# The turning of x inside the sparse projections, four weight tiles taken by token group

**Profile.** One profiled execution on the slowest core, in us unless ns is written; L12 is line 12 of the kernel. 1 busy time (PEld: TensorE's weight loads), 2 busy tenths in 40 slices (PEclk: granted clock), 3 DMA queues, 4 the chain that ended last, 5 costly groups with the idle time before them and its releaser, 6 DMA issues.

```text
span 2858.4 us, 48812 instructions; the slowest of 8 cores (2836.3 to 2858.4 us)
## 1 busy us (share of the span) xinstructions
PE 2520.2 (88%) x16544; PEld 1270.5 (44%) x16544; DVE 1264.0 (44%) x2696; ACT 1168.0 (41%) x1482; POOL 789.4 (28%) x1429
## 2 busy tenths in 40 slices
PE   4977789888899899999978777898888998999998
PEld 2445454444444444444435454444444443444443
DVE  4754544234456512222685636433444564122227
ACT  2358791366613511011534697615664144110112
POOL 1144431123203610010641444202331055001018
PEclk9969899989999999999999798999999999999999
DMA  9520003510133162051674000035002134223212
GB/s 183 67 31 2 2 2 40 71 20 9 12 74 82 50 79 37 1 78 23 154 146 60 13 2 2 5 41 82 9 9 72 11 89 70 37 30 48 38 15 118
DMA packets 177759, 136.94 MB, mean 48 GB/s; under 512 B 89328, under 2 KB 162288, under 8 KB 177008
## 3 DMA queue, kind: packets, MB, share of 16 engines
q0 software_dynamic: 159024, 70.24, 21.0%
q1 hardware_dynamic: 18496, 63.59, 7.0%
HBM read 183.57 MB, written 16.78 MB: 70 GB/s over the span
## 4 chain that ended last, share of the span: by engine, by line
PE 68%; DVE 12%; ACT 10%; issue 6%; DMA 2%; POOL 1%; DVEq 1%; ACTq 0%; POOLq 0%; SPq 0%
PE ps L547 12%; PE ps L1596 11%; PE ps L1565 10%; PE ps L1570 10%; ACT PT L907 7%; PE ps L1175 4%; PE ps L1161 4%; PE ps L842 3%; PE ps L1479 2%; PE ps L1145 2%; PE ps L1078 2%; PE ps L1357 2%; PE ps L1365 2%; DVE ac L1282 1%; DMA xf<-x 1%
## 5 line engine op out<-in xcount | busy, mean ns | idle before, releaser
L907 ACT ACTIVATE PT<-ps 128x1024 bf16<-128x1024 f32 (+1 forms) x496 | 438.2, 934 | 114.7 <-PE ps L842 111.2
L1610 ACT ACTIVATE sgt<-ps 128x512 bf16<-128x512 f32 x176 | 105.3, 598 | 631.2 <-PE ps L1565 631.2
L1218 ACT ACTIVATE DT<-ps 128x1024 bf16<-128x1024 f32 (+1 forms) x288 | 277.2, 979 | 178.2 <-PE ps L1145 177.7
L1565 PE MATMUL ps<-h1T,wgub 128*128 128x512 bf16 x1408 | 338.6, 384 | 10.4 <-DMA wgub<-wgu 9.7
L1634 DVE TENSOR_TENSOR AT<-ps,sgt 128x512 bf16<-128x512 f32 x176 | 121.8, 692 | 509.7 <-PE ps L1570 478.8
L1570 PE MATMUL ps<-h1T,wgub 128*128 128x512 bf16 x1408 | 334.6, 381 | 0.0
L1596 PE MATMUL ps<-WDN,AT 128*128 128x512 bf16 x1408 | 306.8, 379 | 0.0
L928 POOL TENSOR_SCALAR_AFFINE_SELECT PT<-PT 128x128 bf16<-128x128 bf16 x512 | 144.3, 304 | 294.4 <-ACT PT L907 291.0
L1161 PE MATMUL ps<-VD,DT 128*128 128x129 bf16 x2176 | 192.9, 231 | 28.3 <-DVE ac L1282 18.5
L1565 PEld LDWEIGHTS ps<-h1T,wgub 128*128 128x128 bf16 x1408 | 138.3, 99 | 177.6 <-issue 18.0
L1570 PEld LDWEIGHTS ps<-h1T,wgub 128*128 128x128 bf16 x1408 | 138.5, 98 | 168.4 <-issue 3.9
(11 more groups left out here) (197 smaller groups left out, 3337.1 us busy)
## 6 DMA issues: line engine op xcount, KB each, us to landing
wgub<-wgu POOLq DMA_DIRECT2D x44, 512.0 KB, 5.5
xf<-x SPq DMA_DIRECT2D x32, 512.0 KB, 5.4
z2acc<-x SPq DMA_DIRECT2D x32, 512.0 KB, 7.5
out<-z2acc SPq DMA_DIRECT2D x32, 512.0 KB, 2.8
WDN<-wdn POOLq DMA_DIRECT2D x44, 256.0 KB, 10.3
mwbuf<-wgm POOLq DMA_DIRECT2D x32, 256.0 KB, 4.5
wbuf<-wn POOLq DMA_DIRECT2D x20, 256.0 KB, 8.6
dwbuf<-wd POOLq DMA_DIRECT2D x20, 256.0 KB, 4.6
```

The lines of the kernel that those rows point to most:

```text
L907: act.activation(out=PT[n % NPT][:, 0:st["width"]], in_=ps[:, b:b + 2, :].rearrange("p a b -> p (a b)")[:, 0:st["width"]], func=AF.Exp, sc ...
L1218: act.activation(out=DT[n % NDT][:].rearrange("p (c q) -> p c q", c=2)[:, :, 0:w], in_=ps[:, b:b + 2, 0:w], func=AF.Exp, scale=0.125).then ...
L1565: mm = pe.matmul(pb(b), lhsT=wgub[j % 3][:, k, 0:128], rhs=h1T[:, k, cs], start=k == 0, stop=k == 7)
```

**Starting point.**

| what | before |
|---|---|
| time, median of 3 runs (lowest to highest) | 2863.98 us (2861.66 to 3041.16) |
| profiled execution, its own time | 2860.05 us |
| its span, slowest core (all cores) | 2858.4 us (2836.3 to 2858.4) |
| TensorE busy | 2520.2 us (88%) |
| VectorE / ScalarE / GpSimd busy | 1264.0 / 1168.0 / 789.4 us |
| chain that ended last | TensorE 68%, VectorE 12%, ScalarE 10%, issue 6%, DMA 2% |

**Task.**

```python
proj = x @ w_in                                  # x (16, 2048, 1024)
(q_nsa, k_c, v_c, k_s, v_s, k_w, v_w, g_nsa, ...) = jnp.split(proj, split_at, axis=-1)
q_rot = rope_partial(q_nsa, pos)                 # rotary on 16 of 64 dims
k_cmp = compress_blocks(k_c, ...); v_cmp = compress_blocks(v_c, ...)
o_cmp, probs = compressed_attention(q_nsa, k_cmp, v_cmp)
o_slc = selected_attention(q_rot, rope_partial(k_s, pos), v_s, idx)
o_win = window_attention(q_rot, rope_partial(k_w, pos), v_w)
```

**Patch.** The turning of the first sequence moves into the projections: ahead of each of the first four token groups TensorE turns four tiles of x. The tiles c, c, k, k come first, by token group (16 units in banks 4 to 7, while the turned tiles use banks 0 to 3); the two rotary tiles and the four tiles of queries follow, by weight tile. The second sequence gets the same order of units. Weight tiles 4 to 7 are now asked for after units 12 to 15, ahead of the compression's weights (w1h); VectorE's memsets of Tq and xh stand ahead of unit 16 instead of unit 0.

```diff
-UNITS = [(kind, j, tg) for kind, j in [("r", 0), ("r", 1), ("c", 0), ("c", 1)] + [("q", j) for j in range(4)]
-         + [("k", 0), ("k", 1)] for tg in range(4)]
+UNITS = [(*kind, tg) for tg in range(4) for kind in (("c", 0), ("c", 1), ("k", 0), ("k", 1))]
+UNITS += [(kind, j, tg) for kind, j in [("r", 0), ("r", 1)] + [("q", j) for j in range(4)] for tg in range(4)]
+def unit_bank(n):
+    return 4 + n % 4 if n < 16 else n % 8
+def unit_tile(n):
+    return n % 4 if n < 16 else n // 4
...
     def np_weights(s, u):
         if u >= 4:
-            pool.wait_ge(*at("proj", (s, 4 * (u - 4) + 3)))
+            pool.wait_ge(*at("proj", (s, 8 + u if u < 8 else 4 * (u - 4) + 3)))
...
     def pe_np(s):
         for n in range(40):
             kind, j, tg = UNITS[n]
+            u = unit_tile(n)
+            if s == 0 and n < 16 and n % 4 == 0:
+                for tt in range(n, n + 4):
+                    if tt >= 4:
+                        pe.wait_ge(*at("xT", (s, tt - 4)))
+                    x_turn(s, tt, tt % 4)
+                pe.wait_ge(*at("xT", (s, n + 3)))
             if tg == 0:
-                pe.wait_ge(*at(f"wbuf{n // 4 % 4}", (s, n // 4)))
-            if n >= 8:
-                for who in FREED[UNITS[n - 8][0]]:
-                    pe.wait_ge(*at(who, (s, n - 8)))
-            proj(n % 8, wbuf[n // 4 % 4], tg).then_inc(*tick("proj", (s, n)))
+                pe.wait_ge(*at(f"wbuf{u % 4}", (s, u)))
+            before = n - 4 if n < 16 else n - 8 if n >= 20 else -1
+            if before >= 0:
+                for who in FREED[UNITS[before][0]]:
+                    pe.wait_ge(*at(who, (s, before)))
+            proj(unit_bank(n), wbuf[u % 4], tg).then_inc(*tick("proj", (s, n)))
...
     def act_np(s):
+        if s == 0:
+            for tt in range(4):
+                x_cast(s, tt)
         for n in range(40):
             kind, j, tg = UNITS[n]
+            if s == 0 and n < 12 and n % 4 == 0:
+                for tt in range(n + 4, n + 8):
+                    x_cast(s, tt)
...
     def dve_np(s):
...
-        for h in range(8):
-            dve.memset(Tq[h][64:96, 0:512], 0.0)
-        dve.memset(xh[0][:], 0.0)
...
-        dve.wait_ge(*at("ropec", s))
-        dve.wait_ge(*at("ropes", s))
         for n in range(40):
...
+            if s == 0 and n < 16 and n % 4 == 0:
+                for tt in range(n, n + 4):
+                    x_keep(dve, s, tt, tt % 4)
+            if n == 16:
+                for h in range(8):
+                    dve.memset(Tq[h][64:96, 0:512], 0.0)
+                for it in range(4):
+                    dve.memset(xh[it][:], 0.0)
+                dve.wait_ge(*at("ropec", s))
+                dve.wait_ge(*at("ropes", s))
...
     def pool_np(s):
+        if s == 0:
+            for u in range(4):
+                np_weights(s, u)
+            pool.wait_ge(*at("lam", 3))
...
+        for u in range(4, 8):
+            np_weights(s, u)
         for it in range(2):
             pool.dma_start(out=w1h[it][:], in_=D["w1"][it], max_dma_last_dim=2048).then_inc(*land(f"w1h{it}", s))
-        for u in range(4, 8):
-            np_weights(s, u)
```

More of the change, by code:

```diff
@@ L52, in prep_shared @@
     kcols = [OFF["k_s"], OFF["k_s"] + 64, OFF["k_w"], OFF["k_w"] + 64]
-    cols = _rotary(OFF["q_nsa"] + 64 * h for h in range(8)) + _rotary(kcols + kcols)
-    for name, w in (("k_c", 128), ("v_c", 128), ("q_nsa", 512), ("k_s", 128), ("k_w", 128)):
-        cols += list(range(OFF[name], OFF[name] + w))
+    cols = []
+    for name in ("k_c", "v_c", "k_s", "k_w"):
+        cols += list(range(OFF[name], OFF[name] + 128))
+    cols += _rotary(OFF["q_nsa"] + 64 * h for h in range(8)) + _rotary(kcols + kcols)
+    cols += list(range(OFF["q_nsa"], OFF["q_nsa"] + 512))
     out["wn"] = _kmajor(w_in[:, cols])
@@ L674, in np_copies @@
         g = 0 if eng is act else 1
-        rows, p_, t0 = slice(64 * g, 64 * g + 64), pb(n % 8), tg * 512
+        rows, p_, t0 = slice(64 * g, 64 * g + 64), pb(unit_bank(n)), tg * 512
         eng.wait_ge(*at("proj", (s, n)))
@@ L685, in act_np @@
     def act_np(s):
+        if s == 0:
+            for tt in range(4):
+                x_cast(s, tt)
         for n in range(40):
             kind, j, tg = UNITS[n]
+            if s == 0 and n < 12 and n % 4 == 0:
+                for tt in range(n + 4, n + 8):
+                    x_cast(s, tt)
             if kind == "q":
                 act.wait_ge(*at("proj", (s, n)))
-                act.copy(out=QU[j][:, tg * 512:(tg + 1) * 512], in_=pb(n % 8)).then_inc(*tick("un_a", (s, n)))
+                act.copy(out=QU[j][:, tg * 512:(tg + 1) * 512], in_=pb(unit_bank(n))).then_inc(*tick("un_a", (s, n)))
             elif kind != "r":
@@ L714, in dve_np @@
             dve.memset(kcmpH[g][:], 0.0)
-        for h in range(8):
-            dve.memset(Tq[h][64:96, 0:512], 0.0)
-        dve.memset(xh[0][:], 0.0)
-        dve.memset(xh[1][:], 0.0)
-        dve.memset(xh[2][:], 0.0)
-        dve.memset(xh[3][:], 0.0)
-        dve.wait_ge(*at("ropec", s))
-        dve.wait_ge(*at("ropes", s))
         for n in range(40):
@@ L725, in dve_np @@
             cs = slice(tg * 512, (tg + 1) * 512)
-            p_ = pb(n % 8)
+            p_ = pb(unit_bank(n))
+            if s == 0 and n < 16 and n % 4 == 0:
[8 more added lines that the diff above has]
+                dve.wait_ge(*at("ropes", s))
             if kind == "r":
@@ L801, in sp_np @@
     def sp_np(s):
+        if s == 0:
+            for tt in range(NTT):
+                x_load(s, tt)
         sp.dma_start(out=ropec[:], in_=D["ropec"]).then_inc(*land("ropec", s))
@@ L806, in sp_np @@
         sp.dma_start(out=seladdc[:].rearrange("p n j -> p (n j)"), in_=D["seladdc"]).then_inc(*land("seladdc", s))
+        sp.wait_ge(*at("un_v", (s, 23)))
+        sp.wait_ge(*at("un_a", (s, 15)))
+        for j in range(2):
+            for g in range(2):
+                to = (KE, KW)[j][g]
+                for r in range(2):
+                    i = 64 * r + 8 * (2 * j + g)
+                    sp.dma_start(out=to[8 * r:8 * r + 8, :], in_=Rr[1][i:i + 8, :]).then_inc(*land("roped", (s, "k", j, g, r)))
         for j in range(4):
-            sp.wait_ge(*at("un_v", (s, 16 + 4 * j + 3)))
+            sp.wait_ge(*at("un_v", (s, 24 + 4 * j + 3)))
             for c in range(2):
@@ L813, in sp_np @@
                         *land("roped", (s, h, r)))
[L814 to L822, removed]
+        sp.wait_ge(*at("roped", (s, 7, 1)))
         end_stage(sp, "sp", s, "np")
@@ L1708, in pe_program @@
         for s in range(NSEQ):
-            if s == 0:
-                pe_x(s)
             pe_np(s)
@@ L1721, in act_program @@
         for s in range(NSEQ):
-            if s == 0:
-                act_x(s)
             act_np(s)
@@ L1750, in dve_program @@
         for s in range(NSEQ):
-            if s == 0:
-                dve_x(s)
             dve_np(s)
@@ L1765, in pool_program @@
         for s in range(NSEQ):
-            if s == 0:
-                pool_x(s)
             pool_np(s)
@@ L1780, in sp_program @@
         for s in range(NSEQ):
-            if s == 0:
-                sp_x(s)
             sp_np(s)
```

**Predicted.** TensorE's matrix products of the sparse projections bound the changed stretch; 8 us less in the first sequence, some 5 less and about 2.5 more in the second, sum 10 to 11 us less: 2853 us, range 2844 to 2864.

**After the run.** The kernel needs nearly the same time, 0.34% less.

The changed kernel takes 2852.70 us (median of 6 runs, lowest 2850.16) against 2861.74 us for the kernel before (6 runs, lowest 2860.95): a ratio of 0.9966, 95% interval 0.9952 to 0.9979, so 6 to 14 us less.

What follows compares the result with a forecast made beforehand.

Steps and rivals of the forecast that it cites:

- First term: First sequence: with x turned between the products, projections end near 121 us instead of 129, 8 us less.
- a change of token group: First sequence, three times: two casts, two turns and a copy in a row on TensorE, about 5.2 us each.
- the slow start: First products of the first sequence run slowly, costing 2.9 us; half of it might come back at each change of group.
- 3 us of stalls: First sequence, last 24 units: rotary units wait for 4.27 us of memsets, and weight tiles are asked for late.
- Second term: Second sequence, new order without turns: some 5 us less wait behind rotary results, about 2.5 us of weight wait added.
- it loses most of its share of the 9.0 us that TensorE sat behind rotary results: Second sequence: the new order removes some 5 us of TensorE's waits for rotary results.
- The weight tiles: Tiles asked for only three units ahead (5.2 us) after taking 11.1 us to land: about 2.5 us wait in second sequence.

**Why the prediction was right in the time, and wrong in one term.**

**The main cause of the 0.34% is that the first sequence's turning of x, which held the first product back until 51.8 us, now runs between the projections.** With the new order of units kept and the turning put back into a stage of its own, the first attention score came at 155.4 us (mean of 8 cores) and with the turning inside at 146.4: 9.0 us. The new order by itself gained nothing (1.1 and 2.0 us lost in the two sequences).

**First term, the first sequence: 8 us less forecast, 8.0 measured, in part by luck.** The start was right (products from 26.1 us forecast, 26.2 measured), and so was the end of the first 16 units (72 to 76 us forecast, 73.1 in the profiled core). But each part was put too high: a change of token group at 5.2 us (measured 4.4 to 4.5), and the slow start that comes back behind it at half of 2.9 us, so 1.45 us each time, where 11 of 24 groups after a change (8 cores, three changes) took 1.3 to 1.7 us more than the 7 us of the others, 0.7 us as a mean. The projections were to end near 121 us, with 3 us of stalls by memsets and a late weight tile; they ended at 117.0 (mean of 8 cores), with about 2.4 us behind rotary results on the profiled core. Then came what the forecast did not have: 2.75 us of wait for the query copies, so that the compression started at 119.7 us, and 0.8 us of slower matmuls in it. The parts put too high and the part left out cancelled.

So the 25.6 us by which the first projection starts earlier are kept only to a third. On the profiled core 13.4 us go to the three changes of group (4.44 + 4.53 + 4.44) and 1.4 to 1.7 us to each of the two groups behind a change that ran slowly (8.47 and 8.75 us instead of 7.07).

**Second term, the second sequence: 2.5 us less forecast, 2.1 us more measured.** The step that failed is "it loses most of its share of the 9.0 us that TensorE sat behind rotary results". The forecast moved rotary work behind the key and compression tiles and looked only at the eight rotary units. It left out what VectorE does next: it put no wait behind the query copies. After unit 15 VectorE has 5.4 us of memsets, 8 x 2.8 = 22.4 us of rotary work and 16 x 1.42 = 22.7 us of query copies, 50.5 us, while TensorE's 24 units are 41.6. In the kernel before, cheap units (keys, one copy of 0.69 us each) stood last and VectorE caught up; now queries stand last, each 1.42 us against TensorE's 1.73, and the compression waits 2.75 us in each sequence, on all cores. In the second sequence the waits behind rotary results fell only from 4.9 to 2.7 us on the profiled cores, these 2.75 us came new, and half of the cores then ran the compression's matmuls slowly (0.9 us as a mean). The runs show it: with the order alone both sequences were slower than before (1.1 and 2.0 us); with the memsets moved out of that row into VectorE's idle time the first sequence came 3.4 us earlier and the second took 4.0 us less; and with more cast buffers, which touch only the turning, the second sequence kept its loss (104.2 us from first projection to first score, against 102.3 before). That the place of the queries matters, apart from the memsets, is worked out and not shown: no run puts the keys back last.

**The weight tiles** were to cost 2.5 us in the second sequence and a part of the 3 us of stalls in the first. They cost 0.4 us in all on the profiled core and at most 1.2 us on another, because VectorE was later still. With VectorE's memsets out of the way the tile of unit 32, asked for behind the compression's weights, became the wait: 3.67 and 2.00 us on the profiled core of that run.

**The sum.** Forecast 2853, measured 2852.7. The stages give 8.0 - 2.1 = 5.9 us less, the whole runs 6 to 14 (9.0 by medians). That the forecast's 10 to 11 us came so near is in part luck: the second term had the wrong sign and missed by 4.6 us, and the scatter of the slowest core is larger than that. The part of the span after the second sequence's first score, in which the code is the same, varies by 11 us among the cores of the kernel before (1287.0 to 1298.1), and no run here says why the slowest core of the changed kernel gained more than the stages do.

**What to carry to other kernels.**

When the order of work changes, add up each engine's work from the change to the next point where all meet, not only the units that moved: the memsets, rotary work and copies that stand after the move belong to the same sum, and cheap units placed last let a late engine catch up (this last is worked out from the rows, not run). Work woven into another stage of an in-order engine pays at each seam (here 4.4 us, four tiles with two buffers), so count the seams and give the inner work enough buffers that only the in-order engine's own part stays in them. For a few tenths of a per cent on eight cores, compare stages core by core; the slowest core's total scatters by more than the effect.

**What the runs showed of the hardware.**

TensorE's clock fell behind seams (changes of token group) in which it was never idle for longer than 1.2 us at a time on the profiled core, and 1.6 us on any. Busy time and granted clock by stretch, of the changed kernel (stretch and length; busy of PE, PEld, DVE, ACT, POOL; PEclk; DMA share; GB/s):

```profile
35.35:39.79 4.44, 2.11 (x33) 1.68 (x30) 3.37 (x5) 3.82 (x7) 0.00 (x0) 1.00 0.43 131
39.79:48.54 8.75, 8.75 (x35) 3.72 (x36) 2.40 (x5) 2.48 (x4) 0.00 (x0) 0.80 0.64 190
...
53.07:60.14 7.07, 7.07 (x35) 3.30 (x36) 2.40 (x5) 2.49 (x4) 0.00 (x0) 1.00 0.82 232
...
64.58:73.05 8.47, 8.46 (x32) 3.35 (x32) 2.40 (x5) 2.63 (x7) 2.62 (x3) 0.83 0.73 174
```

The 32 matmuls that took 8.75 and 8.47 us had a mean granted clock of 0.80 and 0.83, that is part of the stretch at 1.2 instead of 2.4 GHz; those that took 7.07 us had 1.00. The seam ahead of each is much the same, with TensorE busy 2.11 of 4.4 to 4.5 us. Over eight cores 11 of 24 seams were followed by a slow group, and with four buffers for cast tiles (turns mostly in one piece, 1.8 of 3.7 us busy, one wait of 1.9 to 2.2 us) 3 of 24. The Trainium skill, "TensorE: Matmul & The Clock Gate", section "HAM oscillation — how this bites in real kernels", tells of a kernel in which waits for loads between bursts of matmuls make TensorE fall back to half rate, so that each burst starts cold. The trace agrees that a burst behind a seam can start at the lower clock, here at 1.3 to 1.7 us a group; but these seams are not idle throughout as those waits are, and which of two like seams it hits differs from core to core, which no run here explains.

The wait ahead of the compression can bring it too: in the first sequence four of the changed kernel's eight cores ran its 64 matmuls in 7.25 us and four in 8.6 to 8.9 us, after the same 2.6 to 2.8 us without a matmul. On core 0 the granted clock behind it was 1.00 (7.25 us), on core 5 it was 0.81 (8.90 us).
